# Mixer of a two-layer hybrid decoder: another order for splitting two panels' pieces, latents turned ahead of tokens, turned merge halves in banks of their own

### Which function is being tuned?

```
for i in range(DEPTH):                                   # 2 layers
    h = rms_norm(x, mix_norm_g[i])
    proj = h @ w_in[i]
    p_ssd, p_sgu, p_mla, p_gate = split(proj)
    y_ssd = ssd_branch(p_ssd, ...)     # conv of x/B/C, silu, dt = softplus, chunked scan, gated norm
    y_sgu = sgu_branch(p_sgu, ...)     # u * mixed(layer_norm(v))
    y_mla = mla_branch(p_mla, ...)     # latents -> norm -> w_uq, w_ukv -> causal attention
    g_ssd, g_sgu, g_mla = split(sigmoid(p_gate), 3)
    merged = g_ssd * (y_ssd @ w_br_ssd[i]) + g_sgu * (y_sgu @ w_br_sgu[i]) + g_mla * (y_mla @ w_br_mla[i])
    x = x + merged @ w_out[i]
    h = rms_norm(x, ffn_norm_g[i])
    x = x + (swiglu(h, ...) if i % 2 == 0 else moe_ffn(h, ...))
```

### What was edited?

ScalarE and VectorE split two groups of pieces at other places of their programs (the fourth piece of lat with the first of u0, and the last of u0), the latents are turned and read right behind cs, and the second half of `merged` goes to banks 2 and 3 when turned.

```diff
 def psum_jobs():
-    j += ["cs"] + [f"xt{t}{h}" for t in range(NT) for h in range(2)] + ["bt", "cb", "latT0", "latT1"]
+    j += ["cs", "latT0", "latT1"] + [f"xt{t}{h}" for t in range(NT) for h in range(2)] + ["bt", "cb"]
...
 def place_banks():
-        elif name[:-1] in TURN_BANKS:
-            bank[name] = TURN_BANKS[name[:-1]]
+        elif name in TURN_BANKS:
+            bank[name] = TURN_BANKS[name]
...
-TURN_BANKS = {"mT0": 4, "mT1": 5}
+TURN_BANKS = {"mT00": 4, "mT10": 5, "mT01": 2, "mT11": 3}
...
 TensorE, after cs:
+                for t in range(NT):
+                    passed(pe, "lat_normed", t + 1)
+                    turn_over(f"latT{t}", [lat[:, t, c * P:(c + 1) * P] for c in range(3)])
+
                 passed(pe, "silu_made", 6)
...
                 done(last)
 
-                for t in range(NT):
-                    passed(pe, "lat_normed", t + 1)
-                    turn_over(f"latT{t}", [lat[:, t, c * P:(c + 1) * P] for c in range(3)])
                 s, w, _ = panel("uq")
...
 ScalarE, in the loop over the convolution's six results, and after the logarithm:
+                    if i == 6:
+                        lead_mixer(NEEDED["lat0"] + 1)
                     if i:
                         passed(act, "conv_made", i)
...
                 act.activation(dte, dte, ACT.Ln, bias=1.0).then_inc(S["dt_log"], 1)
+                lead_mixer(NEEDED["u00"])
                 for t in range(NT):
                     given(act, f"lat{t}")
...
 VectorE, before the latents' norm:
-                keep_ahead(dve, "lat1")
+                rest_mixer(NEEDED["u00"])
                 passed(dve, "latsq_made", 2)
...
 VectorE, after cs:
                 given(dve, "cs")
+                for t in range(NT):
+                    b = take(dve, f"latT{t}")
+                    give(f"latT{t}", dve.tensor_tensor(latT[:, :, t * P:(t + 1) * P], by(b[:, 0:3 * P], h=P),
+                                                       spread(col("q", 0, 3), P), ALU.mult))
                 dve.tensor_tensor(decay, csv[:, 2, :], csv[:, 0, :], ALU.subtract).then_inc(S["tail_made"], 1)
...
                 give("cb", dve.tensor_tensor(cbm, by(b, h=P), repeat(tri, 4), ALU.mult))
-                for t in range(NT):
-                    b = take(dve, f"latT{t}")
-                    give(f"latT{t}", dve.tensor_tensor(latT[:, :, t * P:(t + 1) * P], by(b[:, 0:3 * P], h=P),
-                                                       spread(col("q", 0, 3), P), ALU.mult))
                 passed(dve, "cs_exp", 2)
```

### What did one profiled run look like?

One profiled execution on the slowest core, in us unless ns is written; L12 is line 12 of the kernel. 1 busy time (PEld: TensorE's weight loads), 2 busy tenths in 40 slices (PEclk: granted clock), 3 DMA queues, 4 the chain that ended last, 5 costly groups with the idle time before them and its releaser, 6 DMA issues.

```text
span 1995.4 us, 24176 instructions
## 1 busy us (share of the span) xinstructions
PE 1940.2 (97%) x9504; PEld 1606.8 (81%) x9504; DVE 1523.7 (76%) x1908; ACT 1260.6 (63%) x1597; POOL 1.2 (0%) x9
## 2 busy tenths in 40 slices
PE   6899999999999999999899999999999999999998
PEld 6678888778879688887788888888888888888787
DVE  6676675654458668665589898988989889898897
ACT  5566575444346555664376776767767677776675
POOL 0000000000000000000000000000000000000000
PEclk9999999999999999999899999999999999999999
DMA  7354425445464444237599999999999999999891
GB/s 227 119 167 131 167 74 180 169 169 189 148 204 131 140 156 159 95 127 277 187 355 361 338 377 338 355 362 337 374 342 352 363 335 376 342 348 367 305 373 60
DMA packets 220036, 497.83 MB, mean 249 GB/s; under 512 B 8630, under 2 KB 14996, under 8 KB 219668
## 3 DMA queue, kind: packets, MB, share of 16 engines
q1 hardware_dynamic: 219924, 496.29, 69.5%
HBM read 495.22 MB, written 1.05 MB: 249 GB/s over the span
## 4 chain that ended last, share of the span: by engine, by line
PE 74%; DVE 3%; ACT 1%; issue 1%; POOLq 0%; DVEq 0%; PEldq 0%
PE ps L940 12%; PE ps L942 12%; PE ps L941 12%; PE ps L931 6%; PE ps L933 6%; PE ps L932 6%; PE ps L1001 3%; PE ps L1003 3%; PE ps L1002 3%; PE ps L1298 2%; PE ps L911 2%; PE ps L1310 1%; DVE w_lo L1738 1%; PE ps L887 1%; DVE w_lo L1802 1%; PE ps L1070 1%
## 5 line engine op out<-in xcount | busy, mean ns | idle before, releaser
L1738 DVE TENSOR_TENSOR w_lo<-piece,w_hi 128x1024 fp32r<-128x1024 f32 (+1 forms) x742 | 855.3, 1215 | 85.4 <-ACT w_hi L1361 85.0
L1361 ACT ACTIVATE w_hi<-piece 128x1024 fp32r<-128x1024 f32 (+1 forms) x742 | 731.8, 1048 | 74.9 <-PE ps L933 37.8
L940 PE MATMUL ps<-w_hi,xg_hi 128*128 128x512 f32 x896 | 354.9, 396 | 3.4 <-POOLq L841 1.8
L942 PE MATMUL ps<-w_hi,xg_lo 128*128 128x512 f32 x896 | 350.2, 391 | 0.0
L941 PE MATMUL ps<-w_lo,xg_hi 128*128 128x512 f32 x896 | 349.7, 390 | 0.0
L1802 DVE TENSOR_TENSOR w_lo<-piece,mixer_hi 128x1024 fp32r<-128x1024 f32 (+1 forms) x192 | 229.1, 1215 | 115.1 <-ACT mixer_hi L1415 114.6
L1415 ACT ACTIVATE mixer_hi<-piece 128x1024 fp32r<-128x1024 f32 (+1 forms) x192 | 198.1, 1050 | 141.3 <-PE ps L1003 118.5
L931 PE MATMUL ps<-w_hi,hid_hi 128*128 128x512 f32 x536 | 209.4, 391 | 1.5 <-DVE hid_lo L1778 1.5
L933 PE MATMUL ps<-w_hi,hid_lo 128*128 128x512 f32 x536 | 208.8, 390 | 0.0
L932 PE MATMUL ps<-w_lo,hid_hi 128*128 128x512 f32 x536 | 208.5, 389 | 0.0
L1001 PE MATMUL ps<-mixer_hi,hT_hi 128*128 128x512 f32 (+1 forms) x480 | 193.8, 404 | 10.9 <-DVE w_lo L1802 6.6
(11 more groups left out here) (288 smaller groups left out, 2437.3 us busy)
## 6 DMA issues: line engine op xcount, KB each, us to landing
piece<-in_moe_w_gate SPq DMA_DIRECT2D x56, 2048.0 KB, 8.5
piece<-in_moe_w_up SPq DMA_DIRECT2D x56, 2048.0 KB, 8.4
piece<-in_moe_w_down SPq DMA_DIRECT2D x56, 2048.0 KB, 8.4
piece<-in_w_in SPq DMA_DIRECT2D x30, 2048.0 KB, 9.6
piece<-in_ffn_w_gate SPq DMA_DIRECT2D x5, 2048.0 KB, 7.9
piece<-in_ffn_w_up SPq DMA_DIRECT2D x5, 2048.0 KB, 7.8
piece<-in_ffn_w_down SPq DMA_DIRECT2D x5, 2048.0 KB, 8.3
piece<-in_w_br_ssd SPq DMA_DIRECT2D x4, 2048.0 KB, 8.2
```

The costliest lines, as they stand in the source:

```text
L940: pe.matmul(b, a_hi, hi[:, cs_], start=(kk == 0), stop=False)
L942: last = pe.matmul(b, a_lo, hi[:, cs_], start=False, stop=(kk == KD - 1))
L1361: act.activation(hi, slots[s][:, at_:at_ + n], ACT.Copy).then_inc(S["hi_made"], 1)
L1738: dve.tensor_tensor(w_lo[s][:, at_:at_ + n], slots[s][:, at_:at_ + n], hi.bitcast(F32), ALU.subtract).then_inc(S["lo_made"], 1)
```

### How long did it take before?

| what | before |
|---|---|
| median of 3 runs | 1997.17 us (1993.99 to 1998.35) |
| the profiled execution's own time, and its span | 1997.51 us, 1995.4 us |
| busy, share of the span: TensorE, VectorE, ScalarE | 97%, 76%, 63% |
| granted TensorE clock, mean over the span | 0.993 |
| TensorE busy in 625 to 660 us (second layer: lat to latT) | 29.29 of 35.00 us |
| TensorE busy in 660 to 760 us (second layer: queries to z) | 99.70 of 100.00 us |
| TensorE busy in 1000 to 1240 us (experts), DMA share there | 240.00 of 240.00 us, 0.97 |

### What was predicted before the run?

TensorE, busy 97% of the span, was taken to set the time. Four gaps, 7.1 us a layer and 14.2 us in two, less about 1 us for new waits, gave 1984 us, between 1980 and 1991.

### Faster or slower?

The edit saved 0.9% of the run time.

| | before | with the change |
|---|---|---|
| median, runs | 1997.74 us, 5 | 1980.06 us (1978.6 to 1981.16), 5 |
| ratio of the times | | 0.991, 95% interval 0.9900 to 0.9921 |
| the profiled execution's own time, and its span | 1997.51 us, 1995.4 us | 1978.60 us, 1976.4 us |
| TensorE busy | 1940.2 us | 1935.4 us |

The kernel became faster by 18.0 us (0.009 of 1997.74; interval 15.8 to 20.0 us; the medians differ by 17.7 us).

A forecast was written before the change was run, and what follows sets the result against it.

The forecast's parts named there:

- 1 us for new waits: Taken off the gain, about 1 us: ScalarE copies the tokens later, and panel u1 is wanted sooner.
- four waits of TensorE in each mixer: Gaps ahead of lat's fourth piece 1.33, u0's last piece 1.80, query product 2.30, out1 1.69 us; 7.1 us a layer.
- the first gap: TensorE's 1.33 us wait ahead of the fourth piece of panel lat, for its low half; earlier rounding removes it.
- The risk named for a slower kernel: u0's earlier rounding stalls ScalarE, query copies wait for u1: at 11.6 us a layer, 2006 us; chance of slower 0.03.

### Why was the prediction right in the mechanism and short in the size?

**The main cause was right.** Forecast were 13.2 us less: 14.2 us of TensorE's idle time, minus 1 us for new waits. Measured were 18.0 us by the ratio of the times (interval 15.8 to 20.0; the medians, 1980.06 and 1997.74 us, differ by 17.7). The prediction named four waits of TensorE in each mixer and said that removing them shortens the kernel, because TensorE bounds it. All four went in both layers, and TensorE's idle time fell by 14.2 us, as summed from the brackets: (1.33 + 1.80 + 2.30 + 1.69) x 2. With only the pieces of lat and u0 split earlier the kernel took 9.2 us less, with only the latents turned ahead of the tokens 5.4 us less, with only the banks changed 4.2 us less (intervals 5.8 to 12.4, 3.0 to 7.6 and 2.4 to 6.2 us); these too are ratios of times, and the medians differ by 9.1, 4.3 and 2.8 us.

**The step that failed was the price of a gap.** The sum took each gap at its bracketed idle time, 7.1 us a layer; removing the four gaps gave 8.1 us. The trace of the kernel before shows why that is too little. Its timeline of TensorE around the first gap (the gap's own row, 64.50 us with a bracket of 1.33 us, stands where the dots are):

```profile
62.61 0.36 PE L1002 MATMUL ps<-w_lo,hT_hi 128*128 128x432 f32 x1
62.81 0.36 PE L1003 MATMUL ps<-mixer_hi,hT_lo 128*128 128x432 f32 x1
...
64.80 0.36 PE L1002 MATMUL ps<-w_lo,hT_hi 128*128 128x432 f32 x1
65.00 0.36 PE L1003 MATMUL ps<-mixer_hi,hT_lo 128*128 128x432 f32 x1
```

In the stream a product starts every 0.195 us, but its row lasts 0.36 us: rows overlap (the profile models where they end), and a bracket begins only where the last row ends. Across the gap two products take 1.69 + 0.30 us, from 62.81 to 64.80 us, in place of 2 x 0.195 us. So the gap cost 1.60 us where its bracket says 1.33. The second layer's mixer shows the whole price. The rows are its first convolution product and the first product of the router, the work right behind it, before the change and with it:

```profile
594.32 0.35 PE L1068 MATMUL ps<-hT_hi,mixer_hi 128*128 128x256 f32 x1 [1.31 <-DVE w_lo L1802]
959.48 0.58 PE L1279 MATMUL ps<-r_w,hT 128*128 128x8 f32 x4 [0.30 <-PE ps L1003]
...
585.04 0.35 PE L1068 MATMUL ps<-hT_hi,mixer_hi 128*128 128x256 f32 x1 [1.31 <-DVE w_lo L1806]
942.09 0.58 PE L1280 MATMUL ps<-r_w,hT 128*128 128x8 f32 x4 [0.30 <-PE ps L1003]
```

That is 365.16 and 357.05 us, 8.1 us less for 7.1 us of brackets, with the clock full in both. With the same price in the first layer the gaps make 16.2 us instead of 14.2 us.

**Left out was the clock.** The sum had no term for it. In the kernel before, the last piece of u0 took longer in the first layer than in the second. Its timeline of TensorE shows the start of the cumulative sums behind it in either layer, and the windows show busy time and granted clock in the first:

```profile
82.15 0.59 PE L1083 MATMUL ps<-small,const 128*128 128x16 f32 x4 [0.30 <-PE ps L1003]
...
649.62 0.50 PE L1001 MATMUL ps<-mixer_hi,hT_hi 128*128 128x512 f32 x1 [1.79 <-DVE w_lo L1802]
...
652.96 0.59 PE L1083 MATMUL ps<-small,const 128*128 128x16 f32 x4 [0.30 <-PE ps L1003]
```

```profile
76.00:80.00 4.00, 2.76 (x8) 0.77 0.00 0
80.00:84.00 4.00, 3.70 (x22) 0.81 0.21 37
```

From the piece's start at 77.24 us to 82.15 us are 4.91 us; from 649.62 to 652.96 us are 3.34 us. The 1.57 us between them are the price of a stretch of about 3.4 us at 1.2 instead of 2.4 GHz (0.23 and 0.19 of 4 us below full clock, doubled). TensorE had run dense matmuls with a gap of 1.33 us and one of 1.80 us before the clock fell.

In the kernel with the change the same windows show 1.00, in two traces. In six traces of kernels that keep some of the four gaps the clock fell once or twice between 30 and 900 us, eight times in all, each time within 1.5 us of the end of a gap of 1.8 us (ahead of u0's last piece) or 2.2 to 2.3 us (ahead of the query product); ten such gaps had no fall behind them. The mean clock over a whole run fits but does not decide: it is 0.9946 and 0.9948 in two groups of runs with the change, 0.9936 and 0.9930 in two groups before, but also 0.9948 with the earlier splitting alone and 0.9950 with all but the splitting, whose traces have a fall each. The Trainium skill describes a related case in TensorE: Matmul & The Clock Gate, section "A second HAM failure mode: psum-queue depth-cycling": in another kernel, frequent short idle times between groups of matmuls let the clock go back and forth between its two levels. These traces agree in that short idle times were followed by a fall and a rise, here behind single gaps and at 1.5 to 1.8 us for each fall.

The measured 18.0 us are thus explained by 16.2 us of gaps and about 1.6 us of one fall of the clock, together 17.8 us; how many falls an execution of the kernel before has on average is known from one trace only. The stretch from the first layer's first convolution product to the second's holds the first layer's gaps and that fall; it went from 573.65 to 564.34 us, and to 563.94 us in the second trace with the change: 9.3 and 9.7 us less, against 8.1 + 1.6. The 19.0 us between the two profiled spans hold a little more: the part from the router to the end was 1.6 us shorter in that trace. It varied between 1033.0 and 1035.9 us over all eight traces, out of step with the number of gaps removed, so it is not credited to the change.

**The deduction of 1 us was wrong.** Of the 4.6 us between the forecast 13.2 and the explained 17.8, the price of a gap makes 2.0, the clock 1.6 and this deduction 1.0. New waits were expected, because the tail is made after the latents and panel u1 is wanted sooner. Both came, but not on TensorE. For the second, the timeline of ScalarE in the kernel with the change shows:

```profile
85.97 2.95 ACT L1416 ACTIVATE mixer_hi<-piece 128x1024 fp32r<-128x1024 f32 x3 [1.67 <-DMA piece<-in_w_in]
```

ScalarE waits 1.67 us for the load of u1, and the token copies start only after the latents were read, 2.78 us behind the start of the cumulative sums in place of 1.87 us; but TensorE has no bracket from the query product on until 177 us, so both are paid by engines that had the time. The risk named for a slower kernel, that the earlier rounding stalls ScalarE ahead of the last Silu, cost nothing either: ScalarE idles 0.69 us for the convolution there, after 3.04 us before.

### What carries over to other kernels?

Where one engine bounds a stage, list its idle gaps with what ended each, and look in the program of the releasing engine for work that stands ahead of the released one without need: here a table load, a norm and some copies stood in front of a 1 us operation that TensorE waited for. Price such a gap from the start of the last row before it to the start of the second row behind it, less two steps of the steady pace, not by the bracketed idle time. And a result bank that is claimed early for an accumulation is busy from the first product on: a short-lived tile that shares it makes the accumulation wait (1.69 us here), and a bank that is free by then costs nothing: out1 started without a wait.

### What did the runs show of the hardware?

Behind single gaps of 1.8 and of 2.2 to 2.3 us in an otherwise dense stream of matmuls TensorE's clock fell to 1.2 GHz for a stretch of about 3.4 us. It did not fall each time, only behind eight of 18 such gaps in six traces, nor at the same gap: in one kernel it fell in u0, in another only behind the query product. Between 30 and 900 us no fall came right behind the gaps of 1.2 to 1.7 us. Each fall cost 1.5 to 1.8 us of time (60.13 against 58.64 us, 301.43 against 299.62 us in the same stretch of two kernels).
